# Front of a diffusion layer kernel: cosine from the folded angle, whole modulation blocks, halved latent work and another load order

### Which function is being tuned?

```python
def _rms(x, g):
    y = xf * lax.rsqrt(jnp.mean(jnp.square(xf), axis=-1, keepdims=True) + EPS)
    return (y * g.astype(jnp.float32)).astype(x.dtype)
...
    m = jax.nn.silu(cond) @ w_mod + b_mod                      # six vectors of 1024
...
    h = _rms(x, p['g_attn_pre']) * (1.0 + scale_a) + shift_a
    proj = h @ p['w_in']                                       # cq 256, ckv 128, kr 32, u 512, v 512
    q = (_rms(cq, p['g_q']) @ p['w_uq']).reshape(B, T, MLA_HEADS, QK_NOPE + QK_ROPE)
    ckv = _rms(ckv, p['g_kv'])
        cos, sin = rope                                        # of row and column times frequencies
        q = jnp.concatenate([q[..., :QK_NOPE], _apply_rope(q[..., QK_NOPE:], cos, sin)], axis=-1)
        k_lat, v_lat = _expand_kv(ckv, _apply_rope(kr, cos, sin), p['w_ukv'])
...                                                            # attention, spatial gating, w_o, gated residual
    f = jnp.square(jax.nn.relu(h @ p['w_ff1'])) @ p['w_ff2']
```

### Which lines change?

Five edits of the front, of group S alone.
- The angle is folded once. The sine is taken of it as before, and the cosine on ScalarE as sin(pi/2 - |angle|). The last folding steps become one clamp. An exponential of one column stands behind the sines.
- Each of the first four modulation blocks is summed and evicted whole, instead of in two halves, in the order 0, 2, 1, 3. The first half of h is evicted once blocks 0 and 2 are there, the second half behind blocks 1 and 3.
- The latents' weight is loaded in two halves, and the latent matmuls run over the first four row blocks of all four tiles, and then over the last four.
- The latents stay in PSUM: ScalarE squares them there with a running sum, VectorE scales them from there. Only the 64 rotary columns are copied.
- The loads come in another order: m.3 and the latents' weight ahead of the context cache, the combined weight and the small query weight ahead of the tokens of group O.

```diff
--- before.py
+++ after.py
@@ -86,7 +86,7 @@
 ]
 
 LOADS = [
-    "m.2 bs m.1 ctx m.3 uqr lat x.O c m.4 u v ones m.5 x.P0 m.6 m.7 m.8 m.9 m.10 m.11 o x.P1 r.S w2.0 r.P0.0 r.P0.1 w1.1 w1.0 w2.1 w1.3 w1.2 w2.3 w2.2 w1.5",
+    "m.2 bs m.1 m.3 lat.0 lat.1 c uqr ctx x.O m.4 u v ones m.5 x.P0 m.6 m.7 m.8 m.9 m.10 m.11 o x.P1 r.S w2.0 r.P0.0 r.P0.1 w1.1 w1.0 w2.1 w1.3 w1.2 w2.3 w2.2 w1.5",
     "w2.4 w1.4 w2.5 w1.6 w1.7 w2.6 w2.7",
 ]
 
...
...
@@ -483,12 +484,22 @@
         for k in range(3):
             spread(k)
 
+        def first_modulation(j):
+            b = m_bank(j, 0)
+            w, arrived = wm(j)
+            claim(b, ("m", j, 0))
+            if j == 0:
+                pe.wait_ge(*Q[5].out_dve.at("sT"))
+            pe.wait_ge(*arrived.at(j))
+            for a in range(4):
+                for kc in range(8):
+                    mm = pe.matmul(b.ap[:, 2 * a:2 * a + 2], w[:, kc, a * 128:(a + 1) * 128], sT[:, 2 * kc:2 * kc + 2], start=kc == 0, stop=kc == 7)
+            mm.then_inc(b.full.mark(("m", j, 0)))
+
         def modulation(j, i):
             b = m_bank(j, i)
             w, arrived = wm(j)
             claim(b, ("m", j, i))
-            if j == 0:
-                pe.wait_ge(*Q[5].out_dve.at("sT"))
             pe.wait_ge(*arrived.at(j))
             if (j // 2) % 3 == 2:
                 for kc in range(8):
@@ -510,14 +521,27 @@
                         mm = pe.transpose(S[i].ap.bitcast(BF16)[:, c:c + 128], XNB["S"][:, t, kc * 128:(kc + 1) * 128], ident_bf[:, :])
                     mm.then_inc(S[i].full.mark(("h", "S", kc)))
 
-        modulation(0, 0)
-        modulation(0, 1)
+        issued = set()
+
+        def first_latents():
+            for part in range(2):
+                pe.wait_ge(*w_lat_in[part].at("w"))
+                pe.wait_ge(*S[part].out_act.at("hS"))
+                pe.wait_ge(*S[part].out_dve.at("hS"))
+                for t in range(4):
+                    b = lat_bank("S", t)
+                    if part == 0:
+                        claim(b, ("lat", "S", t))
+                    for kc in range(4 * part, 4 * part + 4):
+                        mm = pe.matmul(b.ap[:, 0:448], HT["S"][:, kc, t * 128:(t + 1) * 128], w_lat_bf[:, kc, :], start=kc == 0, stop=kc == 7)
+                    if part:
+                        mm.then_inc(b.full.mark(("lat", "S", t)))
+                        issued.add(("lat", "S", t))
+
+        first_modulation(0)
         first_h()
-        for j in range(1, 4):
-            modulation(j, 0)
-            modulation(j, 1)
-
-        issued = set()
+        for j in (2, 1, 3):
+            first_modulation(j)
 
         def context():
 
@@ -546,15 +570,10 @@
 
         def latent(g, t):
             if t == 0:
-                pe.wait_ge(*w_lat_in.at("w"))
-                if g == "S":
-                    pe.wait_ge(*S[1].out_act.at("hS"))
-                    pe.wait_ge(*S[1].out_dve.at("hS"))
-                else:
-                    for kc in range(8):
-                        pe.wait_ge(*(h_bank(g, kc).out_dve if kc % 2 else h_bank(g, kc).out_act).at(("h", g, kc)))
+                for kc in range(8):
+                    pe.wait_ge(*(h_bank(g, kc).out_dve if kc % 2 else h_bank(g, kc).out_act).at(("h", g, kc)))
             lo = 256 if g == "O" else 0
-            hi = 448 if g in ("O", "S") else 416
+            hi = 448 if g == "O" else 416
             b = lat_bank(g, t)
             claim(b, ("lat", g, t))
             for kc in range(8):
@@ -578,7 +597,7 @@
         def turn_queries(g, cc):
             b = bank("cT.%s.%d" % (g, cc))
             claim(b, ("cT", g, cc))
-            pe.wait_ge(*lat_dve.at((g, "cqn", 3) if g == "S" else (g, "cqn")))
+            pe.wait_ge(*(lat_bank("S", 3).out_dve.at(("lat", "S", 3)) if g == "S" else lat_dve.at((g, "cqn"))))
             for t in range(4):
                 mm = pe.transpose(b.ap.bitcast(BF16)[:, t * 128:(t + 1) * 128], cqn[:, t, cc * 128:(cc + 1) * 128], ident_bf[:, :])
             mm.then_inc(b.full.mark(("cT", g, cc)))
@@ -763,8 +782,7 @@
                 mm = pe.transpose(b.ap.bitcast(BF16)[:, i * 128:(i + 1) * 128], xn2[:, i, kc * 128:(kc + 1) * 128], ident_bf[:, :])
             mm.then_inc(b.full.mark(("h2", sg, kc)))
 
-        for t in range(4):
-            latent("S", t)
+        first_latents()
         do_units({"ctx": context, "m": modulation, "h": normal_h, "lat": latent, "lT": turn_latents, "cT": turn_queries, "q": query,
                   "qr": lambda i: rotated("qr", w_uqr_bf, i), "qs": lambda i: rotated("qs", w_uqs_bf, i), "K": keys, "V": values, "v": gate_v, "u": gate_u,
                   "sgu": sgu, "s": scores, "pv": weighted, "aT": turn_heads, "o": out_proj, "h2": lambda kc: prep_tr(0, kc)})
@@ -866,15 +884,11 @@
             b, m = Q[6 + k % 2], min(512, 1152 - 512 * k)
             act.wait_ge(*b.full.at(("bc", k)))
             act.activation(out=bc[:, 512 * k:512 * k + m], in_=b.ap[:, 0:m], func=AF.Copy).then_inc(b.out_act.mark(("bc", k)))
-        act.wait_ge(*rope_dve.at(("S", "wrap")))
-        act.activation(out=ST[:], in_=tmpa[:], func=AF.Sin).then_inc(rope_act.mark("ST"))
-        act.wait_ge(*rope_dve.at(("C", "wrap")))
-        act.activation(out=CT[:], in_=tmpa[:], func=AF.Sin).then_inc(rope_act.mark("CT"))
-
-        def first_h():
-            act.wait_ge(*mod_dve.at((3, 1)))
-            for kc in (0, 1, 4, 5):
-                b, c = S[kc // 4], (kc % 4) * 512
+
+        def first_h(part):
+            act.wait_ge(*mod_dve.at((2 + part, 0)))
+            for kc in (4 * part, 4 * part + 1):
+                b, c = S[part], (kc % 4) * 512
                 act.wait_ge(*b.full.at(("h", "S", kc)))
                 act.activation(out=HT["S"][:, kc, :], in_=b.ap.bitcast(BF16)[:, c:c + 512], func=AF.Identity, scale=modA[:, 0, kc, 1:2], bias=modB[:, 0, kc, 1:2]).then_inc(
                     b.out_act.mark("hS"))
@@ -892,18 +906,16 @@
             if g == "O":
                 act.wait_ge(*b.full.at(("lat", g, t)))
                 act.activation(out=lat_o[:, t, :], in_=b.ap[:, 256:448], func=AF.Copy).then_inc(b.out_act.mark(("lat", g, t)))
-            if g == "S":
-                act.wait_ge(*b.full.at(("lat", g, t)))
-                act.activation(out=lat[:, t, :], in_=b.ap[:, 0:448], func=AF.Copy).then_inc(b.out_act.mark(("lat", g, t)))
 
         def first_lat():
             for t in range(4):
-                copy_lat("S", t)
-                if t:
-                    act.wait_ge(*lat_dve.at(("S", t - 1, "ms")))
-                    ln_exp(stat[:, 14 + 2 * t:16 + 2 * t], stat[:, 6 + 2 * t:8 + 2 * t], 1.0, ("lat", "S", t - 1))
-            act.wait_ge(*lat_dve.at(("S", 3, "ms")))
-            ln_exp(stat[:, 22:24], stat[:, 14:16], 1.0, ("lat", "S", 3))
+                b = lat_bank("S", t)
+                act.wait_ge(*b.full.at(("lat", "S", t)))
+                act.activation(out=lat[:, t, 0:256], in_=b.ap[:, 0:256], func=AF.Square, scale=256.0 ** -0.5, accum_out=stat[:, 8 + 2 * t:9 + 2 * t])
+                act.activation(out=lat[:, t, 256:384], in_=b.ap[:, 256:384], func=AF.Square, scale=128.0 ** -0.5, accum_out=stat[:, 9 + 2 * t:10 + 2 * t]).then_inc(
+                    b.out_act.mark(("lat", "S", t)))
+                act.wait_ge(*b.out_act.at(("lat", "S", t)))
+                ln_exp(stat[:, 16 + 2 * t:18 + 2 * t], stat[:, 8 + 2 * t:10 + 2 * t], 1.0, ("lat", "S", t))
 
         def lat_rstd(g):
             act.wait_ge(*lat_dve.at((g, "ms")))
@@ -1010,7 +1022,14 @@
             act.activation(out=h2T[sg % 2][:, kc, :], in_=b.ap.bitcast(BF16)[:, 0:256], func=AF.Identity, scale=modA[:, 1, kc, c:c + 1], bias=modB[:, 1, kc, c:c + 1]).then_inc(
                 b.out_act.mark(("h2", sg, kc)))
 
-        first_h()
+        first_h(0)
+        act.wait_ge(*rope_dve.at("wrap"))
+        act.activation(out=ST[:], in_=tmpa[:], func=AF.Sin).then_inc(rope_act.mark("ST"))
+        act.activation(out=CT[:], in_=tmpa[:], func=AF.Abs).then_inc(rope_act.mark("folded"))
+        act.wait_ge(*rope_act.at("folded"))
+        act.activation(out=CT[:], in_=CT[:], func=AF.Sin, scale=-1.0, bias=quarter[:, 0:1]).then_inc(rope_act.mark("CT"))
+        act.activation(out=pcol[:, 7:8], in_=pcol[:, 2:3], func=AF.Exp)
+        first_h(1)
         first_lat()
         do_units({"sq": square, "xr": x_rstd, "h": normal_h, "lat": copy_lat, "lr": lat_rstd, "cT": turn_queries, "q": query, "K": keys, "V": values, "v": gate_v, "u": gate_u,
                   "vr": v_rstd, "s": scores, "o": out_proj, "or": out_rstd, "pst": lambda: prep_stats(0), "h2": lambda kc: prep_tr(0, kc)})
@@ -1119,16 +1138,35 @@
             step(dve.tensor_tensor(out=tmpa[:, 512:768], in0=tmpa[:, 512:768], in1=tpos[:, 512:768], op=ALU.add), "k_pos")
             step(dve.tensor_tensor(out=ang[:, 512:768], in0=tmpa[:, 512:768], in1=ffr[:, :], op=ALU.mult), "k_ang")
 
-        def angle(name, shift):
```

(98 more changed lines are left out.)

### What does the profiler show before the change?

The page is one execution under the profiler, slowest core; times in us unless marked ns, Lnnn a source line. Parts: engine busy times, 40 slices in busy tenths (PEclk is TensorE's granted clock), DMA queues, the critical chain, the costliest instruction groups (busy, mean ns, idle before and its releaser), DMA issues.

```text
span 661.8 us, 13342 instructions; the slowest of 8 cores (653.9 to 661.8 us)
## 1 busy us (share of the span) xinstructions
PE 576.3 (87%) x4239; PEld 355.3 (54%) x4239; DVE 326.0 (49%) x736; ACT 301.7 (46%) x638; POOL 37.9 (6%) x81
## 2 busy tenths in 40 slices
PE   2326699798896988979999999999999999999996
PEld 1313254364343543446566666666666666666762
DVE  4665945747566789674522432253253225225331
ACT  4223887964358546653432343254234334424231
POOL 8100000000101001020100000000000000000000
PEclk9998999877798999979999999999999999999999
DMA  8999834359597042979999110010010001001001
GB/s 189 162 231 172 151 127 97 60 96 154 98 158 257 1 84 71 194 136 160 169 167 170 38 48 2 0 65 1 1 55 11 1 0 66 1 1 65 1 1 65
DMA packets 14468, 58.34 MB, mean 88 GB/s; under 512 B 3125, under 2 KB 4393, under 8 KB 10306
## 3 DMA queue, kind: packets, MB, share of 16 engines
q0 software_dynamic: 8928, 48.32, 39.0%
q1 hardware_dynamic: 5474, 9.16, 4.2%
HBM read 86.25 MB, written 6.96 MB: 141 GB/s over the span
## 4 chain that ended last, share of the span: by engine, by line
PE 64%; DMA 13%; DVE 8%; issue 7%; ACT 6%; POOL 2%; DVEq 0%; ACTq 0%; POOLq 0%
PE ps L782 22%; PE ps L796 18%; DMA w<-w_ff 5%; PE ps L754 5%; PE ps L809 4%; DMA xfP<-xp 3%; DMA wmA<-w_mod 3%; PE ps L561 3%; PE ps L701 2%; DMA wmB<-w_mod 1%; PE ps L650 1%; PE ps L658 1%; ACT PT L967 1%; PE ps L495 1%; PE ps L725 1%
## 5 line engine op out<-in xcount | busy, mean ns | idle before, releaser
L782 PE MATMUL ps<-h2T,w 128*128 128x256 bf16 x1536 | 197.2, 274 | 4.9 <-DVE h2T L1466 2.1
L782 PEld LDWEIGHTS ps<-h2T,w 128*128 128x128 bf16 x1536 | 150.0, 98 | 60.5 <-issue 7.5
L796 PE MATMUL ps<-w,hid 128*128 128x512 bf16 x640 | 160.2, 379 | 1.1 <-DMA w<-w_ff 1.1
L1024 ACT ACTIVATE rl<-ps 128x256 f32<-128x256 f32 x192 | 73.4, 384 | 184.6 <-PE ps L782 175.8
L1481 DVE TENSOR_TENSOR hid<-rl 128x256 bf16<-128x256 f32 x166 | 69.8, 424 | 154.3 <-ACT rl L1024 150.3
L796 PEld LDWEIGHTS ps<-w,hid 128*128 128x128 bf16 x640 | 60.9, 98 | 48.2 <-issue 1.3
L967 ACT ACTIVATE PT<-ps 128x1024 bf16<-128x1024 f32 x56 | 56.1, 1021 | 18.5 <-PE ps L701 10.2
L754 PE MATMUL ps<-w_o_bf,catT 128*128 128x512 bf16 x192 | 46.1, 384 | 1.2 <-issue 0.6
L1032 ACT ACTIVATE junk<-ps 128x512 bf16<-128x512 f32 x24 | 14.4, 602 | 37.3 <-PE ps L796 23.9
L754 PEld LDWEIGHTS ps<-w_o_bf,catT 128*128 128x128 bf16 x192 | 18.5, 99 | 20.8 <-issue 3.0
L1441 DVE TENSOR_TENSOR otmp<-ps,G_a 128x512 f32<-128x512 f32 x24 | 16.6, 691 | 23.6 <-ACT junk L976 23.2
(11 more groups left out here) (282 smaller groups left out, 714.2 us busy)
## 6 DMA issues: line engine op xcount, KB each, us to landing
w<-w_ff POOLq DMA_DIRECT2D x16, 1024.0 KB, 22.1
wmB<-w_mod POOLq DMA_DIRECT2D x8, 1024.0 KB, 9.8
wmA<-w_mod POOLq DMA_DIRECT2D x4, 1024.0 KB, 19.5
xfP<-xp POOLq DMA_DIRECT2D x8, 512.0 KB, 14.6
xfS<-xs POOLq DMA_DIRECT2D x4, 512.0 KB, 8.0
xfO<-xs POOLq DMA_DIRECT2D x4, 512.0 KB, 35.7
w_o_bf<-w_o POOLq DMA_DIRECT2D x1, 2048.0 KB, 18.0
x<-xs POOLq DMA_DIRECT2D x4, 512.0 KB, 6.3
```

The costliest lines, as they stand in the source:

```text
L782: mm = pe.matmul(b.ap[:, 0:256], w1[fc // 4][:, kc, (fc % 4) * 128:(fc % 4 + 1) * 128], h2T[sg % 2][:, kc, :], start=kc == 0, stop=kc == 7)
L796: mm = pe.matmul(b.ap, hid[r][:, i * 128:(i + 1) * 128], w2[fc // 4][:, fc % 4, half * 512:(half + 1) * 512], start=fc == 0, stop=fc == 31)
L1024: act.activation(out=rl[fc % 2][:, :], in_=b.ap[:, 0:256], func=AF.Relu).then_inc(b.out_act.mark(("f1", sg, fc)))
```

### What were the times without the change?

| | before |
|---|---|
| median of 3 runs | 664.41 us (662.29 to 665.04) |
| span of the profiled execution, slowest core | 661.8 us |
| spans of the 8 cores | 653.9 to 661.8 us |
| TensorE / VectorE / ScalarE busy, whole span | 576.3 / 326.0 / 301.7 us |
| the same, 19 to 48 us | 8.10 / 19.79 / 5.55 us |
| the same, 48 to 64 us | 9.14 / 7.46 / 5.61 us |
| the same, 80 to 120 us | 36.03 / 23.28 / 34.69 us |
| DMA share, 0 to 19, 19 to 48, 48 to 64, 64 to 80 us | 0.83, 1.02, 1.03, 1.00 |

### Did it help?

Run time went down by 1.1%.

| | before | after |
|---|---|---|
| median of the timed runs | 664.41 us | 657.53 us |
| ratio of the time | | 0.9891 (95% interval 0.9869 to 0.9914), 7.2 us less (5.7 to 8.7) |
| span of the profiled execution, slowest core | 661.8 us | 656.0 us |
| start of the latent matmuls, median of the 8 cores | 49.3 us | 41.65 us |
| first transposition of the query latents, median of the 8 cores | 63.9 us | 54.65 us |

One of the five timed runs after was in the chip's slower state (722.36 us); the ratio and the 7.2 us are of the fast runs alone.

What follows compares the result with a forecast made beforehand. The chain to the first transposition of the query latents bounds the front: matmuls from about 41 to 50 us, norms, transposition at about 56, 8 us gained. Keeping 7 to 8 us gives 657.0 us, range 652.5 to 662.5.

Steps and rivals of the forecast that it cites:

- Every engine mostly idle in the first 64 us: Front, first 64 us: engines mostly idle, so the chain to the first transposition of the query latents (63.88 us) counts.
- The angle out of the chain, so that loads set the start: Front: the second angle, 7.1 us on VectorE, leaves the chain; loads then set the start of the latent matmuls.
- The start at about 41 us: Latent matmuls begin at about 41 us instead of 48.85, needing only the first half of h and of the weight.
- Matmuls of 9.0 us: Latent matmuls in the front: they take 9.0 us and end at 50 us.
- The norms, moved from VectorE's statistics to ScalarE, end 5.5 to 6 us behind the matmuls, as before: Latents' norms: about 1.8 us for each ScalarE operation or tile (wording open), ending 5.5 to 6 us behind the matmuls.
- 7 to 8 us of the 8 gained are kept to the end: Behind the front: later loads move with the computation, so 7 to 8 us of the 8 us gained remain.
- The other side, combined weight, context and the other half's tokens arriving too late, with 665 us: Rival: attention stalls on reordered loads, later loads keep the old pace, 665 us; within 0.5% 0.14, slower 0.03.

### Why was the prediction right, and where its terms were off?

The kernel took 657.53 us where 657.0 was predicted, in a range of 652.5 to 662.5, against 664.41 before. The main cause of the 7.2 us: the front's chain up to the first transposition of the query latents became shorter, from 63.9 to 54.65 us (median of the cores; the start of this transposition is called the mark below), and 7.2 of these 9.25 us, nearly 80%, reached the end. No one edit does it. Three limits of the start of the latent matmuls stood close to each other before: h, held back by a second folding of the angle on VectorE (there at 48.5 us on the slowest core), the landing of the latents' weight (46.2 us) and that of the last modulation block (40.4 us). The norms stand behind them in the same chain. So each edit shows its worth only beside the others:

| kernel | first transposition | against before | ratio of the time |
|---|---|---|---|
| before | 63.9 us | | 1 |
| before, single folding alone | 60.95 | -2.95 | 0.9974 |
| after, in one piece and folded twice | 58.15 | -5.75 | 0.9912 |
| after, norms on VectorE | 57.25 | -6.65 | 0.9906 |
| after, old order of loads | 56.15 | -7.75 | 0.9924 |
| after, latent matmuls in one piece | 55.2 | -8.7 | 0.9883 |
| after, folded twice | 54.65 | -9.25 | 0.9898 |
| after | 54.65 | -9.25 | 0.9891 |

- *Every engine mostly idle in the first 64 us.* Not so for VectorE, which was busy for 19.79 of the 29 us from 19 to 48 us, nor for the DMA engines, with a share of 1.02 there. The forecast was added up from the chain and did not use this.
- *The angle out of the chain, so that loads set the start.* Right: after the change both waits ahead of the latent matmuls end with a landing (5.46 us for the last modulation block, 1.53 us for the weight). But the prediction read the second folding's 7.1 us as what the change removes, and that is only part of the story. Removed alone from the old kernel it moved the mark by 2.95 us and the time by 1.7 us (interval 0.3 to 3.2), since the last modulation block and the weight landed close behind it (about 40.4 and 46.4 us, medians). Put back into the changed kernel it moved the mark by nothing, since the second half of h, 3.6 us late, was there at 45.9 us, while TensorE still worked on the first half; with the matmuls in one piece as well, it cost 2.95 us.
- *The start at about 41 us.* Right: 41.65 us. The last block was put at 38 us and landed at 39.0 (slowest core); the halves of the weight at 40.5 and 43, and landed at 41.2 and 43.8. With the old order of loads alone put back, the start was 43.6 us and the mark 1.5 us later.
- *Matmuls of 9.0 us.* Right: 8.74 us.
- *The norms, moved from VectorE's statistics to ScalarE, end 5.5 to 6 us behind the matmuls, as before.* This is the term that was mis-sized. ScalarE was put at 1.8 us a tile and took 1.30, and the wait was 4.65 us. The prediction gave the new norms no gain at all; with the old ones put back the mark came 2.6 us later, because VectorE then takes 1.98 us a tile and all four tiles come at once. At the mark that is the largest share of any single edit undone, though in the total it shows as 1 us only, within the intervals. The wait of 4.65 us, where 5.5 to 6 were forecast, makes up most of the difference between the 8 us forecast at the mark and the 9.25 measured.
- *7 to 8 us of the 8 gained are kept to the end.* Right in size, 7.2, and in part by luck: the mark moved by 9.25 us instead of 8, and more of it was lost than the prediction allowed, and the two misses cancel. The reason given, that later loads are issued behind events of the computation and move with it, agrees with the last gate matmuls of S, still 9.0 us earlier, and with the output weights, issued 7.3 us earlier (170.25 against 177.55 us, medians of the cores). What is lost comes later, and the prediction had no term for it. Between the last gate matmul and the last score matmul against the first set of keys, four cores had the full clock before and took 28.4 or 28.5 us; after, all eight had a mean clock of 0.78 to 0.83 and took 30.9 or 31.0 us, and the gain in the median fell from 9.0 to 7.5 us. From the first output projection to the MLP the median went from 97.5 to 98.5 us; there the cores with a mean clock of 0.90 to 0.93 took 99.2 to 100.4 us and those with 0.94 to 0.97 took 96.7 to 97.8, before and after alike. The traces show the lower clock beside the lost microseconds; why more cores had it after the change, and what would bring it back, was not tried. Over the seven changed kernels of the table, the sum of the time saved is 40.7 us (from the ratios, by 664.41 us) for 50.3 us at the mark, 0.8.
- *The other side, combined weight, context and the other half's tokens arriving too late, with 665 us.* It did not occur. TensorE's longest waits for a load behind the front are for later modulation blocks, 3.4 us, as before (3.0).

Not settled: how the 7.2 us split in the total. The intervals of the totals are 2.5 to 5 us wide, wider than most shares, so the split rests on the mark in the front. There the matmuls in one piece and the angle folded twice together still leave 5.75 us of gain, and of it only the norms (2.6 us) and the order of loads (1.5 us) were tried, each against the full change. Two parts of the change were never undone by themselves: the modulation blocks summed and evicted whole in the order 0, 2, 1, 3, and the exponential behind the sines, which moves a table load of 1.28 us out of the norms (it stood there at 55.50 us before). The kernel with the matmuls in one piece was no slower than the changed one (ratio 0.9883 against 0.9891, intervals that overlap), so whether halving them is worth anything in the total is open.

### What carries over to other kernels?

Where several limits stand close behind each other, read the distance to the next one before pricing an edit: the second folding of the angle, 7.1 us on VectorE, was worth 3 us when it alone was taken out, nothing beside the halved matmuls, and 3 us with the other edits but the matmuls in one piece. Work of a chain that can begin on half of its inputs covers a late second half, but it lets all results come at once, and then the engine behind them, 1.3 or 2.0 us a tile here, sets the end. Here the later loads hung on events of the computation, and the output weights were issued 7.3 us earlier with it; a kernel whose loads do not move was not tried. A part of the gain, some 2 to 3 us of 9.25, was gone at the end all the same, beside a lower clock in the traces.

### What did the runs show of the hardware?

- Three small loads, 64, 16 and 128 KB, put back ahead of the latents' weight, delayed the landing of its first half from 41.15 to 43.1 us (medians of the cores; 40.4 to 41.9 us and 42.8 to 43.8 us, no overlap). Blocks of 1024 KB come about 6.4 us apart (TensorE's sums begin right behind the landings, at 32.68 and 39.13 us), so 208 KB by their bytes would be 1.3 us by this estimate. GpSimd also issued the half 2.0 us later, at 12.9 instead of 10.9 us; whether the rest is the later issue or the small rows was not tried apart. For the last modulation block, behind the first two of them, the delay was 0.7 us in the median (38.8 and 39.5 us), and 0.5 us by bytes.
- A change of ScalarE's table took 1.28 us and no more: after the change two activations of h started at 28.46 and took 1.45 us, the load stands at 29.92, and the sine starts at 31.22. The Trainium skill, "ScalarE: Activation LUTs", section "What ACT_TABLE_LOAD costs", gives the same load of about 1283 ns and adds a drain of about 1380 ns, for about 2.66 us in total. Here no drain is seen: from the end of the activation before to the start of the one behind it are 1.3 us, and the measurement decides.
